# B, C and time-step columns of a two-layer hybrid encoder projected by token instead of by column

**Profiler page.** One profiled execution on the slowest core, in us unless ns is written; L12 is line 12 of the kernel. 1 busy time (PEld: TensorE's weight loads), 2 busy tenths in 40 slices (PEclk: granted clock), 3 DMA queues, 4 the chain that ended last, 5 costly groups with the idle time before them and its releaser, 6 DMA issues.

```text
span 1437.3 us, 19925 instructions
## 1 busy us (share of the span) xinstructions
PE 1411.2 (98%) x7406; PEld 1196.5 (83%) x7406; DVE 1164.5 (81%) x1018; ACT 993.0 (69%) x950; POOL 47.3 (3%) x47
## 2 busy tenths in 40 slices
PE   9998999999998999999999999999999999999997
PEld 8887999988886788888888888888888888888885
DVE  6967554547967788988988898888889889989887
ACT  7666434336775677877777777787787777778775
POOL 2000000000000000000000000000000000000000
PEclk9999999999999999999999999999999999999999
DMA  9553555355435799999999999999999999999993
GB/s 355 205 176 118 175 177 186 123 182 193 140 97 180 276 371 386 350 387 388 381 373 388 387 362 388 387 360 387 388 367 381 388 387 361 388 387 361 387 388 147
DMA packets 216519, 438.46 MB, mean 305 GB/s; under 512 B 8384, under 2 KB 14672, under 8 KB 216464
## 3 DMA queue, kind: packets, MB, share of 16 engines
q1 hardware_dynamic: 212272, 423.42, 81.8%
q0 software_dynamic: 3904, 14.21, 3.3%
q10 hardware_dynamic: 288, 0.08, 0.0%
HBM read 429.30 MB, written 8.39 MB: 305 GB/s over the span
## 4 chain that ended last, share of the span: by engine, by line
PE 90%; DVE 5%; ACT 3%; issue 1%; DMA 0%; ACTq 0%; DVEq 0%
PE ps L1506 87%; PE ps L1918 2%; DVE w_lo L920 1%; ACT w_hi L532 1%; DVE xn L945 0%; PE ps L1901 0%; DVE xdt L942 0%; PE ps L1526 0%; DVE xbc L945 0%; DVE raw L942 0%; DVE w_lo L942 0%; DMA gains<-p_gains_dram 0%; ACT xn L560 0%; ACT hT_hi L579 0%; ACT w_hi L551 0%
## 5 line engine op out<-in xcount | busy, mean ns | idle before, releaser
L942 DVE TENSOR_TENSOR w_lo<-stage,w_hi 128x2048 fp32r<-128x2048 f32 (+1 forms) x340 | 766.3, 2270 | 104.8 <-ACT w_hi L551 99.9
L551 ACT ACTIVATE w_hi<-stage 128x2048 fp32r<-128x2048 f32 x336 | 644.7, 1919 | 176.2 <-PE ps L1506 170.5
L1506 PE MATMUL ps<-w_hi,hT_hi 128*128 128x512 f32 (+1 forms) x1088 | 428.4, 394 | 3.1 <-DVE hT_lo L942 2.3
L1506 PE MATMUL ps<-w_hi,hT_lo 128*128 128x512 f32 (+1 forms) x1088 | 421.2, 387 | 0.0
L1506 PE MATMUL ps<-w_lo,hT_hi 128*128 128x512 f32 (+1 forms) x1088 | 420.4, 386 | 0.0
L1506 PEld LDWEIGHTS ps<-w_hi,hT_hi 128*128 128x128 f32 x1088 | 204.8, 188 | 45.0 <-issue 5.2
L1506 PEld LDWEIGHTS ps<-w_hi,hT_lo 128*128 128x128 f32 x1088 | 204.6, 188 | 42.5
L1506 PEld LDWEIGHTS ps<-w_lo,hT_hi 128*128 128x128 f32 x1088 | 205.0, 188 | 38.7
L920 DVE TENSOR_TENSOR w_lo<-stage,w_hi 128x2048 fp32r<-128x2048 f32 (+4 forms) x72 | 146.6, 2041 | 97.0 <-ACT w_hi L532 96.8
L1506 PE MATMUL ps<-w_hi,hid_hi 128*128 128x512 f32 x536 | 210.3, 392 | 0.0
L1506 PE MATMUL ps<-w_hi,hid_lo 128*128 128x512 f32 x536 | 208.7, 389 | 0.0
(11 more groups left out here) (247 smaller groups left out, 825.5 us busy)
## 6 DMA issues: line engine op xcount, KB each, us to landing
stage<-e_gate_dram SPq DMA_DIRECT2D x112, 1024.0 KB, 8.2
stage<-e_up_dram SPq DMA_DIRECT2D x112, 1024.0 KB, 8.5
stage<-e_down_dram SPq DMA_DIRECT2D x112, 1024.0 KB, 8.1
stage<-w_in_dram SPq DMA_DIRECT2D x20, 1024.0 KB, 7.1
stage<-w_gate_dram SPq DMA_DIRECT2D x10, 1024.0 KB, 5.1
stage<-w_up_dram SPq DMA_DIRECT2D x10, 1024.0 KB, 5.1
stage<-w_down_dram SPq DMA_DIRECT2D x10, 1024.0 KB, 4.8
stage<-w_out_dram SPq DMA_DIRECT2D x8, 1024.0 KB, 5.0
```

What stands on the lines that cost most here:

```text
L551: return nc.scalar.activation(out, in_, ACT.Copy)
L942: return nc.vector.tensor_tensor(out, a_, b_, op)
L1506: return nc.tensor.matmul(out, lhsT, rhs, start=start, stop=stop, skip_group_check=True)
```

**Old kernel.**

- median of 3 runs: 1438.23 us (1437.62 to 1438.45)
- profiled execution: its own time, its span: 1439.17 us, 1437.3 us
- busy: PE, PEld: 1411.2 us (98%), 1196.5 us (83%)
- busy: DVE, ACT, POOL: 1164.5 us (81%), 993.0 us (69%), 47.3 us (3%)
- mean granted TensorE clock: 0.996
- HBM read: 429.30 MB

**Task.**

```python
h = rmsnorm(x, attn_norm[layer])
proj = h @ w_in[layer]                      # 256 x 3080
(da_q, da_k, da_v, ssm_z, ssm_xbc, ssm_dt, ret_q, ret_k, ret_v, ret_g) = split(proj)
# ssm_xbc: 768 columns = 512 x, 128 B, 128 C; ssm_dt: 8 columns
xbc = silu(causal_dwconv(ssm_xbc, conv_w, conv_b))      # 4 taps along the tokens
dt = softplus(ssm_dt + dt_bias)
...
```

**Change tried.** The 264 columns are projected by token into banks 2 and 3. ScalarE copies them out with the scale of each token: B and C first into a buffer of 256 columns by 2 token blocks, then the time steps to their place. TensorE turns B and C in four 128x128 transposes into bank 5, from the middle of the first half of the next range; VectorE copies bank 5 to the convolution's input. The small transposes of the time steps and their copies go. In ScalarE's list the SiLU of the first convolution part now stands ahead of the new copies, and those ahead of a weight split and the bias tap; in VectorE's list a split moves ahead of the copy, and the time steps' work ahead of the next split.

```diff
-RANGES = [(C_XBC, 512, 512), (C_XBC + 512, 264, 264), (0, 512, 512), (C_RQ, 512, 0), (512, 512, 0),
+RANGES = [(C_XBC, 512, 512), (C_XBC + 512, 264, 0), (0, 512, 512), (C_RQ, 512, 0), (512, 512, 0),
...
+        bc_tok = vz[:, :, 0:S]
...
-        dt_t = xdt[0:SSM_H, 0, 0:S]
...
-            def dt_back(c):
-
-                act.wait_ge(s["dt_t_done"], c + 1)
-                copy(dt_raw, ps[:, 3, 0:TB * SSM_H].rearrange("p (b h) -> p b h", b=TB)).then_inc(s["dt_read"], 1)
+            def bc_tokens(c):
+
+                act.wait_ge(s["rstd_ready"], 2 * c + 1)
+                act.wait_ge(used, after("in", c, R_BCD))
+                for tb in range(TB):
+                    last = nc.scalar.activation(bc_tok[:, tb, :], ps[:, 2 + tb, 0:S], ACT.Copy, scale=x_rstd[:, tb:tb + 1])
+                last.then_inc(s["bc_ready"], 1)
+                for tb in range(TB):
+                    last = nc.scalar.activation(dt_raw[:, tb, :], ps[:, 2 + tb, S:S + SSM_H], ACT.Copy,
+                                                scale=x_rstd[:, tb:tb + 1])
+                last.then_inc(s["dt_read"], 1)
...
                 split_hi(1)
                 split_hi(1)
+                ssd_silu(c, 0)
+                bc_tokens(c)
+                split_hi(1)
                 ssd_tap(c, 1)
-                ssd_silu(c, 0)
-                split_hi(1)
-                dt_back(c)
                 split_hi(1)
                 ssd_silu(c, 1)
...
                 elif r == R_BCD:
-                    tt(raw[:, 4:6, CONV - 1:], two[0], rr, ALU.mult)
-                    last = tt(dt_t, ps[0:SSM_H, pair + 1, 0:S], mix_row[0:SSM_H, :], ALU.mult)
+                    dve.wait_ge(s["bc_turned"], layer + 1)
+                    last = nc.vector.tensor_copy(raw[:, 4:6, CONV - 1:], ps[:, 5, :].rearrange("p (c t) -> p c t", c=2))
...
+                split_lo(1)
                 evict_t(c, R_BCD)
+                ssd_dt(c)
                 split_lo(1)
                 ssd_conv(c, 1, 2)
                 ssd_conv(c, 1, 1)
                 ssd_conv(c, 1, 0)
-                split_lo(1)
-                ssd_dt(c)
                 evict_t(c, R_QK)
...
-                    if r - 2 in (R_XS, R_BCD, R_QK):
+                    if r - 2 in (R_XS, R_QK):
                         pe.wait_ge(s["evicted_t"], TRANSPOSED(c, r - 2))
-                    else:
+                    elif r - 2 != R_BCD:
                         pe.wait_ge(s["evicted"], BY_TOKEN(c, r - 2))
...
+                    if (r, half, i) == (R_QK, 0, 2):
+                        bc_turn(c)
...
-            def dt_turn(c):
-
-                pe.wait_ge(s["evicted_t"], TRANSPOSED(c, R_BCD))
-                for tb in range(TB):
-                    last = nc.tensor.transpose(ps[:, 3, tb * SSM_H:(tb + 1) * SSM_H], dt_t[:, tb * P:(tb + 1) * P],
-                                               ident[0:SSM_H, 0:SSM_H])
-                last.then_inc(s["dt_t_done"], 1)
+            def bc_turn(c):
+
+                pe.wait_ge(s["bc_ready"], c + 1)
+                for i in range(2):
+                    for tb in range(TB):
+                        at = i * S + tb * P
+                        last = nc.tensor.transpose(ps[:, 5, at:at + P], bc_tok[:, tb, i * P:(i + 1) * P], ident)
+                last.then_inc(s["bc_turned"], 1)
...
                 project(c, R_QK, 0)
-                dt_turn(c)
                 project(c, R_QK, 1)
```

More of the change, by code:

```diff
@@ L302, in trunk @@
             evicted_t rows_ready tpose hi_t hT_ready evicted
-            dt_t_done dt_read dt_abs dt_exp a_ready cum_done cum_read exp_cum conv_tap conv_done conv_silu
+            bc_ready bc_turned dt_read dt_abs dt_exp a_ready cum_done cum_read exp_cum conv_tap conv_done conv_silu
             cb_done cb_read xs_t xs_read rowcum d_ready e_done m_ready dec_ready ydiag st_done st_read yoff
```

**Forecast.** The prediction took TensorE to set the pace in both layers' projections, with VectorE bounding layer 0's delayed stretch. It added 3.0 + 3.0 us for the layers and 2.0 us for the clock, 8 us: 1446 us, range 1441 to 1450.

**Outcome.**

| | before | after |
|---|---|---|
| median | 1437.92 us (1437.07 to 1438.45, 4 runs) | 1446.8 us (1446.13 to 1447.0, 4 runs) |
| profiled execution, span | 1437.3 us | 1445.2 us |
| mean granted TensorE clock | 0.996 | 0.992 |

What follows compares the result with a forecast made beforehand.

Steps and rivals of the forecast that it cites:

- What bounds the stretch: Projections of both layers: TensorE sets the pace, in layer 1 with matmuls from 335.63 to 383.63 us.
- its sum for layer 0: Layer 0 projections: VectorE, the engine bounding that stretch, comes about 3 us later, as its split and query-key copy await TensorE.
- The saving: TensorE's middle range, per layer: 48 columns by token instead of 72 matmuls, some 2.6 us less; four transposes cost 0.66 us.
- The wait: Layer 1 transposes, behind taps, SiLU and copies, start near 358.3 us; TensorE arrives at about 353.4 us and idles 4.9 us.
- What the wait costs: Layer 1's half range ends at 361.9 us instead of 358.9, plus 3.0 us; layer 0 about 3 us later too.
- The clock: TensorE after its two 5 us waits: a low-clock stretch each time, estimated 1 us each or more, 2.0 us in the sum.
- Later stages: After the projections: no slack to swallow the delay; layer 1's chain continues in matmuls to 383 us.
- The other side: Wait hidden or shorter than read, only TensorE's saving of about 2.2 us per layer counts: 1434 us; over 0.2% faster 7%.

**Why the prediction was right.**

The measured 1446.8 us lies 0.8 us from the forecast 1446 us, and the wait that was forecast is the one that the trace shows. The main cause of the slowdown: the projection by token does save TensorE work, but its result goes through two copies on ScalarE that were placed behind a SiLU, and that SiLU waits for VectorE's last convolution taps; TensorE, which has the transposes next in its own list, stood still for 5.92 us in layer 0 and 4.95 us in layer 1 and came back at half rate. With the two copies ahead of the SiLU and all else kept, the kernel took 1434.3 us beside 1437.5 us for the kernel before; the change took 1446.8 us beside 1437.9 us. With the copies left behind the SiLU, but the transposes half a range later in TensorE's list, the waits fell to 3.92 and 2.07 us and the kernel took 1439.5 us.

- **What bounds the stretch.** The prediction opened with TensorE setting the pace in both layers, but its sum for layer 0 went by VectorE. The sum was right: with the copies ahead of the SiLU, layer 1's stretch, where TensorE had no wait left for them, was 2.5 us shorter than in the kernel before. Layer 0's was only 0.8 us shorter, and VectorE worked through it without a wait.
- **The saving.** It forecast 2.6 us less in the range itself, from 72 matmuls of 0.119 us against 48 of 0.122 us. The trace agrees: TensorE's last matmul before the transposes starts at 355.66 us and ends at 355.94 us; less the 2.56 us by which the layer began later that is 353.38 us, and 353.4 us was forecast.
- **The wait.** It forecast that the transposes of layer 1 would start near 358.3 us. They start at 360.88 us in a layer that begins 2.56 us later, so at 358.32 us. The steps are there one by one: taps until 359.0 us, SiLU of 1.06 us, copies of 0.83 us, then the transposes. The Trainium skill, "TensorE: Matmul & The Clock Gate", section "Architectural detail: the array is 16× 32×32, not 1× 128×128", says that ScalarE takes its instructions strictly in order; the trace agrees, as the copies' data was there from about 353 us, and they ran only behind the SiLU, at 360.01 us.
- **What the wait costs.** It put 3.0 us on each layer apart from the clock. Measured: 4.85 us for layer 0 and 3.86 us for layer 1 with the clock in it. With 24 and 20 matmuls of no use put in ahead of the wait, so that TensorE stayed at work, 1.87 and 1.33 us of that went, which leaves 2.98 and 2.53 us. In layer 0 the road was the one forecast, VectorE's next split, which waited 5.12 us. But the sum left out that the six taps of the convolution's second part (2.71 us) had moved behind that split: with TensorE kept at work the split came 0.73 us later than before the change, counted from VectorE's split ahead of the last taps, and 2.25 us of the 2.98 us came behind it. That 3.0 us was met in layer 0 is thus partly luck. What the old order would have saved there was not tried.
- **The clock.** This is the term that was mis-sized: an estimated 1 us or more a layer, counted as 1 us, against 1.87 and 1.33 us. In layer 0 the four transposes took 1.12 us at half rate and the 24 matmuls behind them 4.29 us; with the copies ahead of the SiLU the same took 0.66 and 2.89 us. That is 0.46 + 1.40 = 1.86 us. The Trainium skill, "TensorE: Matmul & The Clock Gate", section "Loop structure matters more than you think", names a long wait for DMA between matmuls as what makes TensorE run cold. Here the wait was for ScalarE's copy, and the trace agrees, with 0.50 granted from 38 to 42 us.
- **What was not foreseen.** Later stages were taken as unchanged. In the two traces they differ by two clock stretches of opposite sign: the low-clock stretch that the kernel before has at 76 us did not come (-1.59 us), and the one in the routing part was longer (+1.48 us). The first is missing in the traces of the three other kernels with the new form too; one trace of the kernel before does not show whether the change removed it. That these nearly cancel is luck, and so is part of the close total. The two layers cost 4.85 + 3.86 = 8.7 us and the medians differ by 8.9 us, where 8.0 us was forecast; the 7.9 us between the two profiled executions holds a start that was 0.70 us earlier, and the forecast started from a median of 1438.2 us, which a fourth run moved to 1437.9 us. Why the routing part's low clock lasted longer was not tried.
- **The other side.** It named 1434 us as the time if the wait were hidden and only TensorE's saving counted. With the copies ahead of the SiLU the kernel did take 1434.3 us, but the kernel before took 1437.5 us beside it, so the gain was 3.2 us and not 4.4 us: layer 1 gave 2.5 us and layer 0 only 0.8 us, where 2.2 us a layer was named.

**What to carry to other kernels.**

When work moves from one engine to a chain through another (here project, copy on ScalarE, transpose back), the saving is counted on the first engine, but the price is set by what stands ahead of the new step in the second engine's list: follow that item to what it waits for, and compare its time with the time at which the first engine needs the result. A wait that opens in a list of matmuls costs its own length and can cost a stretch at half rate behind it, here 1.3 to 1.9 us more for a wait of 5 to 6 us. Where the order is free, the step that another engine waits for goes ahead of one that nobody needs yet; that swap turned a loss of 8.9 us against the kernel before into a gain of 3.2 us here.

**What the runs showed of the hardware that was not expected.**

- A short wait can be followed by the lower clock, and a longer one need not be. In the kernel before, TensorE waited 1.36 us at 72 us, among small matmuls, and the granted clock was 0.50 from 76 to 78 us; 32 matmuls took 8.13 us and not 6.54 us. With the copies ahead of the SiLU it waited 2.6 us at 33 us, and the clock stayed at 1.00 (first two lines below). That the first wait lay among small matmuls does not explain it: with the transposes moved to the end of the half range, TensorE waited 2.07 us in layer 1 between the same dense matmuls, and the clock was at 0.50 from 360 to 362 us (the last two lines). What decides between the two was not tried.

```profile
34.00:36.00 2.00, 0.45 (x5) 1.00 1.06 374
36.00:38.00 2.00, 2.00 (x19) 1.00 1.05 353
...
359.10 1.11 PE L1609 MATMUL ps<-const,vz 128*128 128x128 f32 x4 [2.07 <-ACT vz L598]
...
360.00:362.00 2.00, 2.00 (x12) 0.50 0.74 188
```

- Such stretches also come and go where the work is the same. In the routing part of layer 1 the clock of the kernel before was at 0.50 in one window, from 468 to 470 us, and that of the change at 0.50 to 0.52 in three, from 474 to 480 us (windows of before, then of after). The same 32 matmuls took 5.00 us there before and 6.33 us after, most of the 1.48 us by which the rest of the kernel was longer. With the copies ahead of the SiLU the clock stayed at 1.00 there. It also differs from one execution to the next of one kernel: the 21 runs of the kernel before went from 1435.5 us, at a mean granted clock of 0.999, to 1440.5 us, at 0.994.

```profile
468.00:470.00 2.00, 1.95 (x9) 0.50 1.01 386
470.00:472.00 2.00, 2.00 (x18) 0.86 1.03 376
```

```profile
474.00:476.00 2.00, 1.97 (x8) 0.50 1.04 406
476.00:478.00 2.00, 2.00 (x12) 0.50 1.05 400
478.00:480.00 2.00, 2.00 (x11) 0.52 0.91 242
```
